# Experts written out, first row gather issued in the choosing stage, and tile 14's router logits ahead of tile 15's transposes

## The chip, the cores and the metric

The kernel runs on one core of a Trainium2 chip. The metric is the device time of one execution in microseconds (us), as the median of several runs. The core has five engines with instruction streams of their own, which wait for each other by semaphores: TensorE (PE in the profile: matrix products and transposes), VectorE (DVE), ScalarE (ACT), GpSimd (POOL) and SyncE (SP, which here only issues DMAs). GpSimd issues the indirect DMAs, which gather or scatter rows by a list of indices.

## The reference, cut to what matters

One encoder layer over a sequence of 2048 tokens of width 1024, in f32: a mixer of windowed attention and a bidirectional mLSTM, then cross-attention to 256 memory tokens, then a mixture of 16 experts in which each expert chooses its 256 tokens. Only the last step and its router are touched:

```
def expert_choice_ffn(h, w_router, b_router, w_gate, w_up, w_down):
    logits = h @ w_router + b_router                       # (tokens, 16)
    aff = softmax(logits, axis=-1)
    gval, idx = top_k(swapaxes(aff, 1, 2), C)              # C = 2*2048/16 = 256 tokens per expert
    xe = h[bidx, idx]
    hid = silu(xe @ w_gate) * (xe @ w_up)                  # per expert, 1024 -> 1024
    ye = (hid @ w_down) * gval[..., None]
    return zeros_like(h).at[bidx, idx].add(ye)
x = x + expert_choice_ffn(rmsnorm(x, norm_ffn_g), ...)
```

## The kernel before, in words

The program is a row of stages. Each is a block with one instruction stream per engine, written in order by hand; nothing is planned automatically. A stage ends with its semaphores cleared and a barrier of all engines, so no engine begins the next one before all have ended. The stages are the input projection, the mixer, the memory's keys and values, the token pass (`token_pass`), the choosing stage (`choose_tokens`) and the experts (`experts`).

**Precision.** Every operand of a large product is split into a high and a low part (ScalarE writes the high one, VectorE the difference), and a product is three matmuls: high by high, high by low, low by high.

**Token pass** (from line 1362). 16 tiles of 128 tokens. For each, TensorE projects the mixer's output, does the cross-attention and its output product (`add_memory`, line 1586), VectorE adds the residual into `x2`, takes its sum of squares (line 1779), GpSimd raises it to a power (line 1483), VectorE scales to `h3` (line 1786), SyncE writes `h3` to HBM. TensorE transposes `h3` (`turn_h3`, line 1596), ScalarE copies it to `h3T` (line 1698, two buffers, by parity of the tile), and TensorE multiplies it with the router's weights (`logits`, line 1605) into bank `acc[2]`, from which VectorE takes them (`take_logits`, line 1795). The work is skewed: in pass n of TensorE's loop, tile n is projected, tile n-1 goes through attention and `turn_h3`, and tile n-2 gets its logits, behind `turn_h3(n-1)`. VectorE's order in a pass is: add attention (n-1), scale h3 (n-1), take logits (n-2). Pass 16 has `turn_h3(15)` then `logits(14)`; pass 17 has only `logits(15)`. `acc[2]` also takes the first half of `add_memory`, so `logits(n)` waits for `x2_ready` beside `h3T_ready` and `logits_taken`. Behind the last logits come six small steps of VectorE and ScalarE (softmax over 16 experts), and the stage ends.

**Choosing stage** (from line 1893). VectorE and TensorE search each expert's threshold in 15 rounds, then find each token's slot. GpSimd meanwhile makes tables (lines 1943 to 1963), the last of them with `tables_made`; it has nothing to do after that. For the first two experts (`READY = 2`) the lists are made here: VectorE builds 16 one-hot tiles (`one_hots`, line 1866), TensorE sums them into a list (`sum_lists`, line 1873), VectorE keeps it (`keep_list`, lines 1880 to 1890, the last of which signals `idx_ready`). Expert e + 2's list is made inside the expert stage, beside expert e. SyncE loads the first half of expert 0's weights early on.

**Expert stage** (from line 2072). For each expert GpSimd copies its list to `now` (line 2148) and gathers its 256 rows of `h3` from HBM in two indirect DMAs to `xe` (line 2152). TensorE transposes them in four turns (line 2191), ScalarE writes `xh` (line 2257) and VectorE `xl` (line 2310). Then for f = 0 to 7 it does 48 gate and up products (line 2222, bank `pg`), and one step later 12 down products (line 2209, bank `py`); in the last four steps it also transposes the next expert's rows. ScalarE and VectorE split the weights (`guh`/`gul`, lines 2247 and 2299; `wdh`/`wdl`, lines 2253 and 2305) and compute silu and product (lines 2269 and 2322). At the end the result is scaled and GpSimd adds it to the output rows (line 2168, an indirect DMA that adds). SyncE loads the weights, 12 MB per expert, each piece when its buffer has been split. Experts 0 to 13 are a hardware loop of seven passes with two experts in its body, on TensorE, VectorE, ScalarE and GpSimd; SyncE's loads are a loop of 15 passes of one expert each; semaphore values, slices of the lists and weight addresses are worked out in registers from the loop's counter. Experts 14 and 15 are written out behind it. The lists of experts 2 to 15 are made in the loop (`has_list`). The core of it:

```
with eng.Fori(0, EXPERTS // 2 - 1) as i:
    for b in range(2):
        body(2 * i + b, b, False)
body(EXPERTS - 2, 0, False)
body(EXPERTS - 1, 1, True)
```

`p.hold(eng)` increments a semaphore that nothing waits for.

Of the kernel before, what the change touches and what calls it, by code (L numbers as in the profile page):

```python
# [7 lines left out]
U32 = mybir.dt.uint32  # L8
# [7 lines left out]
P = 128  # L16
D = 1024
KD = D // P
SEQ = 2048
TILES = SEQ // P  # L20
# [22 lines left out]
EXPERTS = 16  # L43
FF = 1024
CAP = 2 * SEQ // EXPERTS
# [529 lines left out]
def gate_terms(nc, a, k, s, t, r, wipes, loads):  # L575
# [6 lines left out]
    with Phase(nc, "gate") as p:  # L582
# [112 lines left out]
        def _(pe):  # L695
# [19 lines left out]
            pe.transpose(pC[:, 0:P], t["ei"][:], k["ident"][:]).then_inc(ei_turned, 1)  # L715


def steps_with_tail(eng, step):


    step(0, 0, 0, True, False)
    with eng.Fori(0, TILES // 2 - 2) as i:
        step(2 * i + 1, i, 1, True, True)
        step(2 * i + 2, i + 1, 0, True, True)
    for n in range(TILES - 3, TILES + 1):
        step(n, n // 2, n % 2, n < TILES, True)


def within(n, first, last):

    return not isinstance(n, int) or first <= n <= last

# [629 lines left out]
def token_pass(nc, a, k, s, out, mkT, mv, aff, w):  # L1362
# [5 lines left out]
    HALF = D // 2  # L1368
# [3 lines left out]
    with Phase(nc, "token") as p:  # L1372
# [119 lines left out]
        def _(pe):  # L1492
# [116 lines left out]
            for n in range(LAST + 3):  # L1609
                if n <= LAST:  # L1610
                    project_out(n, 0)
                if 1 <= n <= LAST + 1:
                    turn_weights(n - 1)
                if n <= LAST:
                    project_out(n, 1)
                if 1 <= n <= LAST + 1:
                    heads(n - 1)
                if n <= LAST:
                    turn_x1(n)
                if 1 <= n <= LAST + 1:  # L1620
                    add_memory(n - 1)
                if n + 1 <= LAST:
                    turn_mix(n + 1)
                if n <= LAST:
                    queries(n)
                if 1 <= n <= LAST + 1:
                    turn_h3(n - 1)
                if n <= LAST:
                    turn_queries(n)
                if n >= 2:  # L1630
                    logits(n - 2)
                if n <= LAST:
                    scores(n)
# [213 lines left out]
class Lists:  # L1847
# [5 lines left out]
    def __init__(self, p):  # L1853
        self.slot = p.sb("slot", [P, TILES * EXPERTS])
        self.slots = p.sb("slots", [P, CAP], BF16)
        self.val = p.sb("val", [P, EXPERTS, TILES, self.PARTS], BF16)
        self.idx = p.sb("idx", [P, CAP // P, EXPERTS], U32)
        self.gval = p.sb("gval", [P, CAP // P, EXPERTS])
        self.hot = p.sb("hot", [P, TILES, CAP], BF16)
        self.got = p.sb("got", [P, CAP // P, self.PARTS])  # L1860
        self.numf, self.gsum = p.sb("numf", [P, CAP // P]), p.sb("gsum", [P, CAP // P])

    def one_hots(self, dve, e, tiles):
# [28 lines left out]

def choose_tokens(nc, a, k, aff, ls, early):

# [6 lines left out]
    with Phase(nc, "choose") as p:  # L1901
# [32 lines left out]
        def _(pool):  # L1934
# [27 lines left out]
            then(pool.tensor_tensor(flat(rest2), flat(rest), val[:, :, :, 3], ALU.subtract))  # L1962
            pool.tensor_copy(val[:, :, :, 4], flat(rest2)).then_inc(m["tables_made"], 1)

        @block.tensor
# [106 lines left out]
def experts(nc, a, k, s, out, ls, gu, wd, views):  # L2072
# [12 lines left out]
    with Phase(nc, "moe") as p:  # L2085
        guh, gul = ([p.sb(f"{n}{f}", [P, 2, KD, P], F32R) for f in range(RING)] for n in ("guh", "gul"))
        wdh, wdl = ([p.sb(f"{n}{f}", [P, D], F32R) for f in range(2)] for n in ("wdh", "wdl"))
        xe = p.sb("xe", [P, TH, D])
        xh, xl = ([p.sb(f"{n}{b}", [P, KD, CAP], F32R) for b in range(2)] for n in ("xh", "xl"))
        gs, hid = p.pair("gs", [P, CAP]), p.pair("hid", [P, CAP])  # L2090
        hh, hl = p.pair("hh", [P, CAP], F32R), p.pair("hl", [P, CAP], F32R)
        ye = [p.sb(f"ye{h}", [P, D]) for h in range(TH)]
        now = [p.sb(f"now{b}", [P, TH], U32) for b in range(2)]
        pg = [p.ps(f"pg{b}", [P, 2, CAP]) for b in range(2)]
# [23 lines left out]

        @block.sync
        def _(sp):  # L2120
# [5 lines left out]
            def load(e, q, w_e, w_q):  # L2126
                at = slice(w_q * 2 * P, (w_q + 1) * 2 * P)

                sp.wait_ge(m["gul_ready"], e * FT + (4 + 2 * q + 2))
                p.hold(sp)  # L2130
                for x, v in enumerate((wg_v, wu_v)):
                    sp.dma_start(gu[q % 2][:, x], v[bass.ds(w_e, 1), :, :, at].rearrange("o p k f -> (o p) k f")).then_inc(gu_in[q % 2], 16)
                sp.wait_ge(m["wdl_ready"], e * FT + (4 + 2 * q + 2))
                p.hold(sp)
                sp.dma_start(wd[q % 2][:], wd_v[bass.ds(w_e, 1), :, 2 * w_q:2 * w_q + 2].rearrange("o p f d -> (o p) f d")).then_inc(wd_in[q % 2], 16)
# [8 lines left out]
        def _(pool):  # L2144
            pool.sem_inc(m["ye_sent"], 1)

            def gather(e, b):
                pool.tensor_copy(now[b][:], idx[:, :, bass.ds(e, 1)].rearrange("p h o -> p (h o)")).then_inc(m["now_ready"], 1)
                pool.wait_ge(m["now_ready"], e + 1)
                p.hold(pool)  # L2150
                for h in range(TH):
                    pool.indirect_dma_start(out=xe[:, h, :], out_offset=None, in_=s["h3"],
                                            in_offset=bass.IndirectOffsetOnAxis(ap=now[b][:, h:h + 1], axis=0)).then_inc(xe_in, 16)

            gather(0, 0)

            def body(e, b, last):
                pool.wait_ge(m["turned"], e * TURNS + TURNS)
                if not last:

                    pool.wait_ge(m["idx_ready"], e + 1 if has_list(e) else EXPERTS - ls.READY + 1)
                    p.hold(pool)
# [3 lines left out]
                p.hold(pool)  # L2166
                for h in range(TH):
# [7 lines left out]
            each(pool, body)  # L2175
            pool.wait_ge(xe_in, 16 * TH * EXPERTS)

        @block.tensor
        def _(pe):
# [3 lines left out]

            def turn(e, c):

                if c == 0:
                    pe.wait_ge(xe_in, e * (16 * TH) + 16 * TH)
                pe.wait_ge(m["xl_ready"], e * TURNS + c + 1)
# [3 lines left out]
                mm.then_inc(m["turned"], 1)  # L2192

            for c in range(TURNS):
                turn(0, c)

# [42 lines left out]
        def _(act):  # L2239
# [25 lines left out]
            def body(e, b, last):  # L2265
# [15 lines left out]
                for half in range(2):  # L2281
                    act.activation(ye[0][:, half * HALF:(half + 1) * HALF], py[half][:], ACT.Copy,
                                   scale=gval[:, 0, bass.ds(e, 1)]).then_inc(m["ye_act"], 1)

# [3 lines left out]
        def _(dve):  # L2288
# [30 lines left out]
            def body(e, b, last):  # L2319
# [22 lines left out]
                for half in range(2):  # L2342
                    dve.tensor_scalar(ye[1][:, half * HALF:(half + 1) * HALF], py[2 + half][:], gval[:, 1, bass.ds(e, 1)],  # L2343
                                      None, ALU.mult).then_inc(m["ye_dve"], 1)
# [16 lines left out]
def build(nc, a, out):  # L2361
    s = {n: nc.dram_tensor(f"scratch_{n}", shape, F32).ap() for n, shape in SCRATCH.items()}
    with Phase(nc, "keep") as keep, nc.allow_non_contiguous_dma(reason="gains and other small columns"):
# [19 lines left out]
        with Phase(nc, "lists") as held:  # L2383
# [8 lines left out]
            choose_tokens(nc, a, k, aff, ls, first)  # L2392
            experts(nc, a, k, s, out, ls, gu, wd, (wg_v, wu_v, wd_v))
# [23 lines left out]
```

## Time and profile before

| | us |
|---|---|
| median of 3 runs | 2827.33 |
| lowest, highest | 2822.58, 2831.45 |
| the profiled execution's own time | 2828.95 |
| its span | 2827.2 |

| engine | busy us | share |
|---|---|---|
| TensorE, matmul | 2596.5 | 92% |
| TensorE, weight load | 2315.0 | 82% |
| VectorE | 1369.7 | 48% |
| ScalarE | 1102.4 | 39% |
| GpSimd | 343.4 | 12% |

The profile is of one execution. The span runs from its first instruction to its last; times in it are us from its start. Busy TensorE is not TensorE at its peak, as products overlap. The mean granted clock of TensorE was 0.961 of full speed. The token pass ends at about 1573, the choosing stage runs from 1574 to 1628, the experts from 1629 to the end. A row of the timeline has the start, the time that the instruction or the run of like instructions took, the engine, the line, what it writes and reads, how many, and in brackets how long the engine stood idle before and what ended that. A row of the chain of waits in order of time has start, us and what; "issue" is time in which the engine waited for nothing that the profile shows. The granted clock is in shares of full speed: 1.00 is 2.4 GHz, 0.50 is 1.2 GHz.

### The profile page before, as it was taken

To read this page: it belongs to the slowest core of one execution; us is meant where nothing else is said; L and a number is where in the kernel's file an instruction comes from. 1 tells how busy PE (TensorE), PEld (TensorE's weight loads), DVE (VectorE), ACT (ScalarE), POOL (GpSimd) and SP (SyncE) were. 2 spreads that over 40 slices of the span, in tenths; PEclk is the share of its full clock that TensorE was granted. 3 is DMA by queue.
4 is the path that set the end of the run, shared out by engine and by line. 5 is a ranking of instruction groups with operands and counts; after the bars stand their busy time and mean duration, and the time that the engine had idled before them with its cause. 6 is when DMAs were issued, how large, how long until landed. Compare 5 with 4: busy or idle time off the path is not lost. (4 is left out here: it accounts for less than half of the span.)

```text
span 2827.2 us, 45546 instructions
## 1 busy us (share of the span) xinstructions
PE 2596.5 (92%) x17109; PEld 2315.0 (82%) x17109; DVE 1369.7 (48%) x2623; ACT 1102.4 (39%) x2150; POOL 343.4 (12%) x429
## 2 busy tenths in 40 slices
PE   7999999948999779999999289999999999999997
PEld 6887799937888658888887279898989998989996
DVE  6535600045666543333333755555555555555553
ACT  6533211125665443232332044444444444434442
POOL 2000000013343301111111111011010000010000
PEclk9999999978999889999999589999999999999998
DMA  5212111166676431111211256666656665656662
GB/s 172 86 64 68 56 57 62 46 165 206 174 182 172 118 135 60 60 60 69 81 60 38 104 164 209 199 206 208 209 180 209 195 211 187 208 181 201 208 210 71
DMA packets 295235, 392.32 MB, mean 139 GB/s; under 512 B 24192, under 2 KB 236160, under 8 KB 295040
## 3 DMA queue, kind: packets, MB, share of 16 engines
q1 hardware_dynamic: 285824, 355.96, 39.5%
q0 software_dynamic: 9216, 33.56, 4.9%
q8 instruction: 147, 2.41, 0.4%
q14 instruction: 48, 0.39, 0.0%
HBM read 324.19 MB, written 65.27 MB: 138 GB/s over the span
## 5 line engine op out<-in xcount | busy, mean ns | idle before, releaser
L2222 PE MATMUL moe_pg<-moe_xh,moe_guh 128*128 128x256 f32 x2048 | 587.1, 287 | 26.4 <-issue 21.8
L2222 PE MATMUL moe_pg<-moe_xl,moe_guh 128*128 128x256 f32 x2048 | 584.4, 285 | 0.0
L2222 PE MATMUL moe_pg<-moe_xh,moe_gul 128*128 128x256 f32 x2048 | 584.1, 285 | 0.0
L2222 PEld LDWEIGHTS moe_pg<-moe_xh,moe_guh 128*128 128x128 f32 x2048 | 397.7, 194 | 36.1 <-issue 31.7
L2222 PEld LDWEIGHTS moe_pg<-moe_xl,moe_guh 128*128 128x128 f32 x2048 | 397.9, 194 | 3.2
L2222 PEld LDWEIGHTS moe_pg<-moe_xh,moe_gul 128*128 128x128 f32 x2048 | 397.8, 194 | 0.0
L2299 DVE TENSOR_TENSOR moe_gul<-lists_gu,moe_guh 128x2048 fp32r<-128x2048 f32 x128 | 293.6, 2294 | 178.3 <-ACT moe_guh L2247 178.3
L2247 ACT ACTIVATE moe_guh<-lists_gu 128x2048 fp32r<-128x2048 f32 x128 | 243.2, 1900 | 57.3 <-PEq L2180 57.3
L2269 ACT ACTIVATE moe_gs<-moe_pg 128x256 f32<-128x256 f32 x128 | 49.2, 384 | 465.3 <-PE moe_pg L2222 465.2
L2209 PE MATMUL moe_py<-moe_wdh,moe_hh 128*128 128x512 f32 x512 | 205.1, 401 | 0.0
L2209 PE MATMUL moe_py<-moe_wdl,moe_hh 128*128 128x512 f32 x512 | 200.4, 391 | 0.0
L2209 PE MATMUL moe_py<-moe_wdh,moe_hl 128*128 128x512 f32 x512 | 199.9, 390 | 0.0
L2322 DVE TENSOR_TENSOR moe_hid<-moe_gs,moe_pg 128x256 f32<-128x256 f32 x128 | 53.9, 421 | 268.2 <-ACT moe_gs L2269 267.9
L316 PE MATMUL proj_pw<-proj_wl,proj_high 128*128 128x256 f32 (+1 forms) x640 | 179.5, 281 | 0.0
L316 PE MATMUL proj_pw<-proj_wh,proj_low 128*128 128x256 f32 (+1 forms) x640 | 179.2, 280 | 0.0
L316 PE MATMUL proj_pw<-proj_wh,proj_high 128*128 128x256 f32 (+1 forms) x640 | 178.8, 279 | 0.0
L2168 POOL DMA_INDIRECT out_x<-moe_ye,moe_now x32 | 51.1, 1597 | 951.0 <-DVE moe_ye L2343 946.1
L2305 DVE TENSOR_TENSOR moe_wdl<-lists_wd,moe_wdh 128x1024 fp32r<-128x1024 f32 x128 | 155.9, 1218 | 2.2 <-ACT moe_wdh L2253 2.2
L2253 ACT ACTIVATE moe_wdh<-lists_wd 128x1024 fp32r<-128x1024 f32 x128 | 133.9, 1046 | 1.5 <-PE moe_py L2209 1.5
L316 PEld LDWEIGHTS proj_pw<-proj_wh,proj_high 128*128 128x128 f32 x640 | 121.4, 190 | 0.2 <-issue 0.2
L316 PEld LDWEIGHTS proj_pw<-proj_wh,proj_low 128*128 128x128 f32 x640 | 121.5, 190 | 0.0
L316 PEld LDWEIGHTS proj_pw<-proj_wl,proj_high 128*128 128x128 f32 x640 | 120.7, 189 | 0.2 <-issue 0.2
(400 smaller groups left out, 5303.1 us busy)
## 6 DMA issues: line engine op xcount, KB each, us to landing
lists_gu<-in_w_exp_gate SPq DMA_DIRECT2D x64, 1024.0 KB, 5.3
lists_gu<-in_w_exp_up SPq DMA_DIRECT2D x64, 1024.0 KB, 7.9
lists_wd<-in_w_exp_down SPq DMA_DIRECT2D x64, 1024.0 KB, 4.9
proj_w<-in_w_in SPq DMA_DIRECT2D x11, 1024.0 KB, 6.1
scratch_wide<-proj_wide SPq DMA_DIRECT2D x64, 128.0 KB, 1.7
mix_qk<-scratch_qkT SPq DMA_DIRECT2D x16, 512.0 KB, 3.8
mix_nm<-scratch_negM SPq DMA_DIRECT2D x32, 256.0 KB, 6.3
mix_ei<-scratch_eiT SPq DMA_DIRECT2D x32, 256.0 KB, 7.1
```

The source lines that it names most:

```text
L316: mm = pe.matmul(bank[:, 0:cols], x[:, c, t * P:(t + 1) * P], y[b][:, c, at:at + cols], start=(c == 0 and n == 0), stop=(c == KD - 1 and n ...
L2168: pool.indirect_dma_start(out=out[0], out_offset=bass.IndirectOffsetOnAxis(ap=now[b][:, h:h + 1], axis=0), in_=ye[h][:], in_offset=None, c ...
L2209: mm = pe.matmul(py[2 * h + half][:], x[f % 2][:, rows], w[f % 2][:, at], start=(f == 0 and n == 0), stop=(f == FT - 1 and n == 2))
L2222: mm = pe.matmul(pg[f % 2][:, q, :], w[f % RING][:, q, c, :], x[b][:, c, :], start=(c == 0 and n == 0), stop=(c == KD - 1 and n == 2))
L2247: act.activation(guh[f % RING][:], gu[q % 2][:, :, :, f % 2 * P:(f % 2 + 1) * P], ACT.Copy).then_inc(m["guh_ready"], 1)
L2253: act.activation(wdh[f % 2][:], wd[q % 2][:, f % 2, :], ACT.Copy).then_inc(m["wdh_ready"], 1)
L2269: act.activation(gs[f % 2][:], pg[f % 2][:, 0, :], ACT.Silu).then_inc(m["gs_ready"], 1)
L2299: dve.tensor_tensor(gul[f % RING][:], gu[q % 2][:, :, :, f % 2 * P:(f % 2 + 1) * P], guh[f % RING][:].bitcast(F32), ALU.subtract).then_inc ...
L2305: dve.tensor_tensor(wdl[f % 2][:], wd[q % 2][:, f % 2, :], wdh[f % 2][:].bitcast(F32), ALU.subtract).then_inc(m["wdl_ready"], 1)
L2322: dve.tensor_tensor(hid[f % 2][:], gs[f % 2][:], pg[f % 2][:, 1, :], ALU.mult).then_inc(m["hid_ready"], 1)
```

## The change

The experts are written out: `each` calls the body 16 times on each engine, with plain numbers for semaphore values, slices and addresses. `has_list(e)` becomes a comparison and is true for experts 0 to 13 as before. The `hold` calls of the expert stage go.

The first expert's list is copied and its two gathers are issued by GpSimd at the end of its stream in the choosing stage, behind a wait for the first `idx_ready`; `xe`, `now` and the semaphore of these two gathers move to the tiles kept over both stages. TensorE waits for that semaphore at the head of the expert stage.

In the token pass `logits(14)` is issued ahead of `turn_h3(15)`. Two helpers that nothing calls are deleted.

```diff
@@ token_pass, TensorE's loop
+                if n == LAST + 1:
+                    logits(n - 2)
                 if 1 <= n <= LAST + 1:
                     turn_h3(n - 1)
                 if n <= LAST:
                     turn_queries(n)
-                if n >= 2:
+                if n >= 2 and n != LAST + 1:
                     logits(n - 2)
@@ Lists
+        self.now = [p.sb(f"now{b}", [P, CAP // P], U32) for b in range(2)]
+        self.xe = p.sb("xe", [P, CAP // P, D])
+        self.rows_in = p.sem("rows_in")
@@ choose_tokens, GpSimd
             pool.tensor_copy(val[:, :, :, 4], flat(rest2)).then_inc(m["tables_made"], 1)
+            pool.wait_ge(m["idx_ready"], 1)
+            then(pool.tensor_copy(ls.now[0][:], ls.idx[:, :, 0]))
+            for h in range(CAP // P):
+                pool.indirect_dma_start(out=ls.xe[:, h, :], out_offset=None, in_=s["h3"],
+                                        in_offset=bass.IndirectOffsetOnAxis(ap=ls.now[0][:, h:h + 1], axis=0)).then_inc(ls.rows_in, 16)
@@ experts
-        xe = p.sb("xe", [P, TH, D])
-        now = [p.sb(f"now{b}", [P, TH], U32) for b in range(2)]
+        xe, now = ls.xe, ls.now
         def each(eng, body):
-            with eng.Fori(0, EXPERTS // 2 - 1) as i:
-                for b in range(2):
-                    body(2 * i + b, b, False)
-            body(EXPERTS - 2, 0, False)
-            body(EXPERTS - 1, 1, True)
+            for e in range(EXPERTS):
+                body(e, e % 2, e == EXPERTS - 1)
         def has_list(e):
-            return not isinstance(e, int)
+            return e + ls.READY < EXPERTS
@@ experts, SyncE
-            with sp.Fori(0, EXPERTS - 1) as e:
+            for e in range(EXPERTS - 1):
                 for q in range(FT // 2):
                     load(e, q, e if q < 2 else e + 1, (q + 2) % (FT // 2))
@@ experts, SyncE's load(), and alike on the other engines
-                p.hold(sp)
-                    sp.dma_start(gu[q % 2][:, x], v[bass.ds(w_e, 1), :, :, at].rearrange("o p k f -> (o p) k f")).then_inc(gu_in[q % 2], 16)
+                    sp.dma_start(gu[q % 2][:, x], v[w_e:w_e + 1, :, :, at].rearrange("o p k f -> (o p) k f")).then_inc(gu_in[q % 2], 16)
@@ experts, GpSimd
-            gather(0, 0)
+            pool.sem_inc(m["now_ready"], 1)
@@ experts, TensorE
-            def turn(e, c):
-                if c == 0:
-                    pe.wait_ge(xe_in, e * (16 * TH) + 16 * TH)
+            def turn(e, c, first=False):
+                if c == 0 and not first:
+                    pe.wait_ge(xe_in, e * (16 * TH))
...
+            pe.wait_ge(ls.rows_in, 16 * TH)
             for c in range(TURNS):
-                turn(0, c)
+                turn(0, c, first=True)
```

## Rows read from the trace of the kernel before

**Rows 1.** The page's chain that ended last, by engine; shares of the span.

```profile
PE 37%; issue 2%; ACT 1%; DVE 1%; DMA 0%; POOL 0%; DVEq 0%; ACTq 0%; POOLq 0%
```

**Rows 2.** The chain in order of time, expert starts: start us, us, what.

```profile
1643.23 11.77 PE moe_pg L2222 x96
1714.51 11.77 PE moe_pg L2222 x96
1785.57 2.89 issue
1788.46 13.07 PE moe_pg L2222 x96
...
2526.33 14.32 PE moe_pg L2222 x96
2600.16 11.78 PE moe_pg L2222 x96
2671.28 11.78 PE moe_pg L2222 x96
2741.49 11.77 PE moe_pg L2222 x96
```

**Rows 3.** Window, TensorE: us, busy (count), granted clock, DMA share, GB/s.

```profile
1789.00:1790.00 1.00, 1.00 (x7) 0.50 1.09 369
```

**Rows 4.** DMA by queue in expert 1's period, 1715 to 1785: packets, MB, share.

```profile
q8 instruction: 5, 0.08, 0.5%
```

**Rows 5.** Timeline, token pass's end: start, us, engine, line, operation, names, [idle before, releaser].

```profile
1537.91 1.86 PE L1605 MATMUL token_acc<-token_w_r,token_h3T 128*128 128x16 f32 x16
...
1560.88 1.97 PE L1596 MATMUL token_pt<-keep_ident,token_h 128*128 128x128 f32 x8 [4.26 <-DVE token_h L1786]
1562.64 3.44 PE L1605 MATMUL token_acc<-token_w_r,token_h3T 128*128 128x16 f32 x16
1562.88 0.60 ACT L1698 ACTIVATE token_h3T<-token_pt 128x512 f32<-128x512 f32 x1 [0.20 <-PE token_pt L1596]
1566.57 3.56 PE L1605 MATMUL token_acc<-token_w_r,token_h3T 128*128 128x16 f32 x16 [0.50 <-DVE keep_aff L1795]
```

**Rows 6.** Two short gaps of TensorE: windows and the timeline.

```profile
1544.30 0.66 PE L1561 MATMUL token_pt<-keep_ident,gates_w_raw 128*128 128x128 f32 x4 [2.72 <-POOL gates_w_raw L1470]
1546.00:1546.50 0.50, 0.50 (x4) 0.50 0.00 0
...
1559.50:1560.00 0.50, 0.00 (x0) 0.50 0.01 0
```

**Rows 7.** Timeline across the seam between choosing and experts.

```profile
1622.54 0.17 DVE L1890 CAST lists_idx<-lists_numf 128x2 uint32<-128x2 f32 x1
1622.62 3.22 DVE L1866 TENSOR_SCALAR lists_hot<-lists_slots,lists_slot 128x256 bf16<-128x256 bf16 x16
1627.61 0.17 DVE L1890 CAST lists_idx<-lists_numf 128x2 uint32<-128x2 f32 x1
1628.93 0.19 POOL L2148 COPY moe_now<-lists_idx 128x2 uint32<-128x2 uint32 x1 [44.26 <-POOLq L69]
1630.06 1.26 POOL L2152 DMA_INDIRECT moe_xe<-scratch_h,moe_now  x1 [0.94 <-POOL moe_now L2148]
1630.99 2.29 DVE L2299 TENSOR_TENSOR moe_gul<-lists_gu,moe_guh 128x2048 fp32r<-128x2048 f32 x1 [3.21 <-ACT moe_guh L2247]
1631.61 2.49 POOL L2152 DMA_INDIRECT moe_xe<-scratch_h,moe_now  x1 [0.30 <-issue]
1637.39 1.97 PE L2191 MATMUL moe_pt<-keep_ident,moe_xe 128*128 128x128 f32 x8 [10.49 <-DMA moe_xe<-scratch_h,moe_now]
1639.17 0.69 DVE L2310 TENSOR_TENSOR moe_xl<-moe_pt,moe_xh 128x512 fp32r<-128x512 f32 x1 [5.89 <-ACT moe_xh L2257]
```

**Rows 8.** Timeline, VectorE's one-hots beside GpSimd's copy in expert 7.

```profile
2169.02 1.07 DVE L1866 TENSOR_SCALAR lists_hot<-lists_slots,lists_slot 128x256 bf16<-128x256 bf16 x5
2169.98 0.19 POOL L2148 COPY moe_now<-lists_idx 128x2 uint32 x1 [6.92 <-DMA out_x<-moe_ye,moe_now]
```

More of the change, by code:

```diff
@@ L715, in _ @@
             pe.transpose(pC[:, 0:P], t["ei"][:], k["ident"][:]).then_inc(ei_turned, 1)
[L718 to L731, printed above, removed]
 def mixer(nc, a, k, s, t, early, room, gate_room):
@@ L1890, in keep_list, with choose_tokens @@
         dve.tensor_copy(column(self.idx), self.numf[:]).then_inc(m["idx_ready"], 1)
-def choose_tokens(nc, a, k, aff, ls, early):
+def choose_tokens(nc, a, k, s, aff, ls, early):
     N = TILES * EXPERTS
@@ L2129, in load @@
                 sp.wait_ge(m["gul_ready"], e * FT + (4 + 2 * q + 2))
-                p.hold(sp)
                 for x, v in enumerate((wg_v, wu_v)):
-                    sp.dma_start(gu[q % 2][:, x], v[bass.ds(w_e, 1), :, :, at].rearrange("o p k f -> (o p) k f")).then_inc(gu_in[q % 2], 16)
+                    sp.dma_start(gu[q % 2][:, x], v[w_e:w_e + 1, :, :, at].rearrange("o p k f -> (o p) k f")).then_inc(gu_in[q % 2], 16)
                 sp.wait_ge(m["wdl_ready"], e * FT + (4 + 2 * q + 2))
-                p.hold(sp)
-                sp.dma_start(wd[q % 2][:], wd_v[bass.ds(w_e, 1), :, 2 * w_q:2 * w_q + 2].rearrange("o p f d -> (o p) f d")).then_inc(wd_in[q % 2], 16)
-            with sp.Fori(0, EXPERTS - 1) as e:
+                sp.dma_start(wd[q % 2][:], wd_v[w_e:w_e + 1, :, 2 * w_q:2 * w_q + 2].rearrange("o p f d -> (o p) f d")).then_inc(wd_in[q % 2], 16)
+            for e in range(EXPERTS - 1):
                 for q in range(FT // 2):
@@ L2147, in gather @@
             def gather(e, b):
-                pool.tensor_copy(now[b][:], idx[:, :, bass.ds(e, 1)].rearrange("p h o -> p (h o)")).then_inc(m["now_ready"], 1)
+                pool.tensor_copy(now[b][:], idx[:, :, e:e + 1].rearrange("p h o -> p (h o)")).then_inc(m["now_ready"], 1)
                 pool.wait_ge(m["now_ready"], e + 1)
-                p.hold(pool)
                 for h in range(TH):
@@ L2161, in body @@
                     pool.wait_ge(m["idx_ready"], e + 1 if has_list(e) else EXPERTS - ls.READY + 1)
-                    p.hold(pool)
                     gather(e + 1, 1 - b)
@@ L2165, in body @@
                 pool.wait_ge(m["ye_dve"], 2 + e * 2 + 2)
-                p.hold(pool)
                 for h in range(TH):
@@ L2175, in _ @@
             each(pool, body)
-            pool.wait_ge(xe_in, 16 * TH * EXPERTS)
+            pool.wait_ge(xe_in, 16 * TH * (EXPERTS - 1))
         @block.tensor
@@ L2282, in body @@
                     act.activation(ye[0][:, half * HALF:(half + 1) * HALF], py[half][:], ACT.Copy,
-                                   scale=gval[:, 0, bass.ds(e, 1)]).then_inc(m["ye_act"], 1)
+                                   scale=gval[:, 0, e:e + 1]).then_inc(m["ye_act"], 1)
             each(act, body)
@@ L2342, in body @@
                 for half in range(2):
-                    dve.tensor_scalar(ye[1][:, half * HALF:(half + 1) * HALF], py[2 + half][:], gval[:, 1, bass.ds(e, 1)],
+                    dve.tensor_scalar(ye[1][:, half * HALF:(half + 1) * HALF], py[2 + half][:], gval[:, 1, e:e + 1],
                                       None, ALU.mult).then_inc(m["ye_dve"], 1)
@@ L2391, in build @@
                 first += [(gu[q][:, 0], wg_v[0, :, :, at]), (gu[q][:, 1], wu_v[0, :, :, at]), (wd[q][:], wd_v[0, :, 2 * q:2 * q + 2])]
-            choose_tokens(nc, a, k, aff, ls, first)
+            choose_tokens(nc, a, k, s, aff, ls, first)
             experts(nc, a, k, s, out, ls, gu, wd, (wg_v, wu_v, wd_v))
```

## The prediction, made before the change was run

> **What bounds the kernel now.** I read the chain of waits first. Its shares by engine [rows 1] give TensorE 37% of the span and no other engine more than 1%; the reader is to see there that "issue", time in which the engine waited for nothing visible, has 2%, some 60 us. Then I followed the chain in order of time through the expert stage, reading where each expert's first 96 products (line 2222) begin [rows 2]. Expert 0 to expert 1 is 1714.51 - 1643.23 = 71.28 us. Expert 1 to 2 is 1788.46 - 1714.51 = 73.95, with a piece "issue" of 2.89 us just ahead of expert 2, and then 96 products that take 13.07 us, where they take 11.77 in experts 0 and 1. The same shows at all six places where the two-expert loop body goes back to its head (ahead of experts 2, 4, 6, 8, 10, 12), up to 14.32 us for the 96 products of expert 12. It does not show where the loop is left (2600.16 to 2671.28, 71.12 us), nor between the two experts already written out, 14 and 15 (70.21 us; they make no list). So TensorE is the bound of the stage, and its only visible slack is at the jump back. A window of one us shows why the products behind the stall are slow: the granted clock is 0.50 there, the lower level (1.2 GHz), while the engine is fully busy [rows 3]. Last I read the timelines around the two seams that the change touches: the end of the token pass [rows 5] and the end of the choosing stage [rows 7].
>
> **Part 1, the experts written out.** Removed: six jumps back, on every engine, and the register arithmetic behind waits and addresses. From expert 0's first product to expert 14's the trace has 2671.28 - 1643.23 = 1028.05 us for 14 periods. Written out, I expect each to be the period that the trace has for its straight piece with a list, 71.12 us: 14 x 71.12 = 995.68. Saved: 32.37 us. With the 71.28 of expert 0 to 1 instead it is 30.1; I take the first, because the 0.16 between them stands ahead of expert 14 as "issue" that has shrunk, what a register computation less would look like. Per jump that is about 5 us: some 3 to 4 of standstill, 1.3 to 2.5 of products at half clock.
> What could be late next? Weights: SyncE's loads do not end a wait of TensorE anywhere in the chain of the stage, and experts 0, 1 and 14 ran at 71.1 to 71.3 us with the same 12 MB each. ScalarE, VectorE and GpSimd also lose their loops, and all are idle for a good part of each expert. The price of writing out is code: 12 more experts' worth has to be read once each. But the instruction queue already moves 5 packets in expert 1's period, inside the loop [rows 4]: the loop body is read again on each pass. So the traffic stays, and what goes is only that it comes too late at the jump. I cost the longer program at 0 inside the span; above zero its bound is a stall as at the jumps at each expert (rival 4). SyncE (whose loop of 15 single experts goes too) and GpSimd issue the same DMAs in the same order.
>
> **Part 2, last but one tile's logits first.** Now TensorE, done with the last tile's memory output, stands 4.26 us until VectorE has scaled h3 (line 1786), then transposes h3 (1.97 us), then does logits of tile 14 (1562.64), then of tile 15, from 1566.57 for 3.56 us [rows 5]. Tile 14's logits need nothing of tile 15's h3: its h3T was there, and the first half of x2, the other thing they wait for, is added before the last memory products end. Moved up, they start at 1556.62 and fit into the gap (1.86 us for the same 16 pieces at full clock). VectorE takes them only behind its scaling of h3, which ends at 1560.8, long before tile 15's need its bank. The new last wait is ScalarE's second copy of h3T, done at 1562.88 + 0.60 = 1563.48. So tile 15's logits start at about 1563.54 instead of 1566.57: 3.0 us. Everything behind them is a chain of small VectorE and ScalarE steps and moves with them.
> Bound from above: the clock. After 4.26 us of standstill it was 0.50 from 1559.5 on [rows 6], so transposes and logits ran slow (1.97 and 3.56 us; 1.86 us for logits at full clock). With the gap cut to 1560.88 - 1558.48 = 2.4 us it may stay up, and logits alone would give 1.7 us more, the transposes ahead of them 0.8: 5.5 in all. Nearest row: a gap of 2.72 us ahead of 1544.30, behind which the clock was 0.50 at 1546.0 [rows 6]. So I take the low clock, 3.0; nothing less, since the order alone gives it.
>
> **Part 3, first gather in the choosing stage.** Now GpSimd copies the list at 1628.93, issues two gathers, and TensorE starts on the rows at 1637.39, after a wait of 10.49 us; the time from copy to rows is 8.46 us [rows 7]. The first list, however, was ready at 1622.54 + 0.17 = 1622.71. From there the same 8.46 us end at 1631.2, beside the making of list 1 (until 1627.8) and the seam between the stages. What is then late: GpSimd has its last descriptor issued 1631.61 + 2.49 - 1628.93 = 5.17 us after the copy, i.e. at 1628.0 where VectorE ends at 1627.8, so the seam comes about 0.2 us later, and with it ScalarE's and VectorE's splitting of the first weights: gul, 1630.99 + 2.29 = 1633.28, becomes 1633.5. VectorE is in order, so the first xl, now at 1639.17, starts at 1633.5 instead of at about 1633.1 which the rows would allow. Saved 1639.17 - 1633.5 = 5.7 us; the rest of the chain to the first product (4.06 us) is unchanged. What is added on GpSimd is one wait (idx_ready) with only the copy and gathers behind it, and the tables, which others need, are ahead of it.
> Not shown in the trace: GpSimd making descriptors while VectorE builds one-hots (16 in 3.22 us, 1622.62 to 1625.84). Bound: at worst it gets nothing done until they end, then all shifts by 3.1 us and 2.6 are saved; were VectorE held up instead, for the whole 1.26 + 2.49 us of issuing, the seam would be 3.75 later and 2.0 saved. The nearest row is a GpSimd copy that began inside such a one-hot burst: 0.19 us, as everywhere [rows 8]. So I take no delay, 5.7. The other end is 6.2 (all of 1628.93 - 1622.71).
> A rule that speaks against this part: the Trainium skill, "SBUF — State Buffer", section "Who interferes with whom", says that a VectorE operation in a two-port mode (16-bit tensor_scalar is one) and a GpSimd operation lock each other out for a whole instruction, and “SBUF: two separate sides” on the same page adds that GpSimd cannot write DMA descriptors meanwhile. By that rule part 3 saves nearer 2.6 than 5.7, and the copy of rows 8 would be too short a case to show it; it is rival 1.
>
> **Sum.** 32.4 + 3.0 + 5.7 = 41.1 us. The profiled execution took 2828.95 us (span 2827.2, 1.75 around it, left alone): 2787.8. It stands 1.6 us above the median of the three runs (2827.33), from which the sum gives 2786.2. Forecast: 2787.
>
> **Rivals.**
> 1. GpSimd is locked out while the one-hots run. For: the burst lies exactly on the 3.2 us in which it now works. Against: rows 8. Saved 38.0: 2790.
> 2. The clock stays up through the short gap at the end of the token pass. For: the gap is shorter than any here behind which it fell. Against: 2.72 us was enough. 2.5 more: 2785.
> 3. The stall is not the jump's: something comes every second expert, such as the scatter's traffic, and it stays. Against: the scatter comes every expert, and the loop's exit has no stall. Only parts 2 and 3 remain, 8.7 us: 2819.
> 4. Slower: the written-out code is read too late. One mechanism, at TensorE's instruction fetch: each of the 15 expert boundaries would cost what a jump costs, 30.3 / 6 = 5.05 us (30.3: 885.65 us from expert 1 to 13 less 12 x 71.28). That is 75.7 us for 30.3 that go: 2828 + 75.7 - 30.3 - 8.7 = 2865. It decides from 41.1 / 15 = 2.7 us a boundary. For: fetch packets and weights share the DMA engines, which were full at the jumps (share 1.09). Against: experts 0, 1, 14 and 15, all read straight on, show none.
> A mild form of the clock could also hurt: if the clock is not up by the first product of expert 0 (the 11.77 us of its first 96 products say that it was), it costs up to 14.32 - 11.77 = 2.5 us; that is in the range.
>
> **How the numbers follow.** Forecast 0.60, rival 1 0.20, rival 2 0.12, rival 3 0.05, rival 4 0.03. All but the last two are far faster. Within 0.3% (8.5 us, about what can be told from no change) is part of rival 3. So faster 0.95, same 0.02, slower 0.03. Range: rival 2 less the spread of the runs (2822.6 to 2831.5, about 4 us each side), 2781; rival 1 and a late clock plus the same, 2795. Rivals 3 and 4 stay out.
>
> **What would show it.** Right: expert starts 71.1 us apart throughout, no "issue" piece ahead of experts 2, 4, ... 12, granted clock 1.00 from expert 0 to 15, and 11.8 us for every first 96 products; logits of tile 14 inside the gap and tile 15's 3.0 us after the transposes begin or less; the first wait of line 2191 for the rows down from 10.5 to about 2 us after the seam. Wrong: any expert period over 72 us; an "issue" wait inside an expert; GpSimd's copy or gathers stretched beside one-hots, or one-hots stretched beside them; the seam more than 0.5 us later behind list 1 than now.

## The result, and the profile after

| | before | changed kernel |
|---|---|---|
| median, us | 2829.39 (4 runs, the 3 of the table above and one more, 2822.58 to 2832.05) | 2794.53 (4 runs, 2791.28 to 2797.89) |
| profiled execution, us | 2828.95 | 2793.16 |
| its span, us | 2827.2 | 2791.4 |

The ratio is 0.9881, with a 95% interval of 0.9858 to 0.9903: 33.7 us less (27 to 40). The forecast was 2787 and 2781 to 2795; the time lies at the upper edge of that range, and the 40.3 us forecast against 2827.33 lie just beyond the far end of what the interval allows. The two profiled executions differ by 35.8 us, where the sum had 41.1.

The chain of waits by engine (shares of the span), to lay beside [rows 1]: "issue" falls from 2% to 1%, and VectorE rises from 1% to 2%.

```profile
PE 38%; DVE 2%; ACT 1%; issue 1%; POOL 0%; DVEq 0%; POOLq 0%; PEldq 0%; ACTq 0%
```

The chain in order of time, expert starts (start us, us, what), to lay beside [rows 2]:

```profile
1637.34 13.73 PE moe_pg L2208 x96
1710.42 11.78 PE moe_pg L2208 x96
1781.55 11.78 PE moe_pg L2208 x96
...
2635.27 11.78 PE moe_pg L2208 x96
2705.51 11.78 PE moe_pg L2208 x96
```

There is no piece "issue" ahead of experts 2, 4, ... 12 any more, and the starts from expert 1 to 14 lie 71.12 to 71.18 us apart. But expert 0's first 96 products take 13.73 us where they took 11.77. Windows of the changed kernel (us, TensorE busy and count, granted clock, DMA share, GB/s) show why: full activity at half clock, until the clock rose within the window from 1641 to 1642.

```profile
1638.00:1639.00 1.00, 1.00 (x7) 0.50 0.87 127
1641.00:1642.00 1.00, 1.00 (x7) 0.61 0.67 235
```

The end of the token pass, timeline, to lay beside [rows 5]; the last row is VectorE taking tile 15's logits.

```profile
1556.92 1.85 PE L1589 MATMUL token_acc<-token_w_r,token_h3T 128*128 128x16 f32 x16
1561.34 1.97 PE L1580 MATMUL token_pt<-keep_ident,token_h 128*128 128x128 f32 x8 [2.57 <-DVE token_h L1772]
1563.35 0.60 ACT L1684 ACTIVATE token_h3T<-token_pt 128x512 f32<-128x512 f32 x1 [0.20 <-PE token_pt L1580]
1564.05 3.57 PE L1589 MATMUL token_acc<-token_w_r,token_h3T 128*128 128x16 f32 x16 [0.73 <-issue]
1567.65 0.17 DVE L1781 TENSOR_TENSOR keep_aff<-token_acc,token_b_r 128x16 f32<-128x16 f32 x1 [6.28 <-PE token_acc L1589]
```

Tile 14's logits (1556.92) stand in the gap. TensorE still waits 2.57 us for h3, and both the transposes (1.97 us) and the last logits (3.57) run as slowly as before.

The seam between choosing and experts, timeline, to lay beside [rows 7]; in the middle a window with the columns TensorE, TensorE's loads, VectorE, ScalarE, GpSimd busy (count), granted clock, DMA share, GB/s.

```profile
1620.03 0.17 DVE L1879 CAST lists_idx<-lists_numf 128x2 uint32<-128x2 f32 x1
1620.11 3.39 DVE L1855 TENSOR_SCALAR lists_hot<-lists_slots,lists_slot 128x256 bf16<-128x256 bf16 x16
1620.27 0.19 POOL L1954 COPY lists_now<-lists_idx 128x2 uint32<-128x2 uint32 x1 [38.12 <-DVE lists_idx L1879]
1620.76 1.34 POOL L1956 DMA_INDIRECT lists_xe<-scratch_h,lists_now  x1 [0.31 <-POOL lists_now L1954]
1622.40 1.06 POOL L1956 DMA_INDIRECT lists_xe<-scratch_h,lists_now  x1 [0.30 <-issue]
1625.28 0.17 DVE L1879 CAST lists_idx<-lists_numf 128x2 uint32<-128x2 f32 x1
1627.00:1627.50 0.50, 0.00 (x0) 0.00 (x0) 0.00 (x0) 0.00 (x0) 0.00 (x0) 0.50 0.10 41
1629.06 1.91 ACT L2233 ACTIVATE moe_guh<-lists_gu 128x2048 fp32r<-128x2048 f32 x1 [59.87 <-PEq L2165]
1629.47 1.94 PE L2176 MATMUL moe_pt<-keep_ident,lists_xe 128*128 128x128 f32 x8 [4.89 <-DVEq L2275]
1631.01 2.29 DVE L2285 TENSOR_TENSOR moe_gul<-lists_gu,moe_guh 128x2048 fp32r<-128x2048 f32 x1 [5.55 <-ACT moe_guh L2233]
1633.22 1.28 DVE L2296 TENSOR_TENSOR moe_xl<-moe_pt,moe_xh 128x512 fp32r<-128x512 f32 x2
1633.96 1.97 PE L2176 MATMUL moe_pt<-keep_ident,lists_xe 128*128 128x128 f32 x8 [2.54 <-DVE moe_xl L2296]
```

GpSimd starts 0.07 us after the first list is there and has issued both gathers by 1623.46. The last of their traffic is in the window of 1627.0 to 1627.5. VectorE has its second list at 1625.45. Yet ScalarE's first instruction of the expert stage comes at 1629.06, 3.6 us later, where before it came 1.3 us after VectorE's end (1629.05 against 1627.61 + 0.17). The rows were there about 2 us before TensorE started on them (1629.47).

Where the 35.8 us are, each from two milestones in the two traces: the token pass reached its last memory product 0.5 us later (1556.69 against 1556.22; nothing there was changed, and over all traces of this study that point varies from 1553.5 to 1561.0); from there to VectorE's taking of tile 15's logits 10.96 us instead of 13.96 (3.0 saved); from there to the first `xl` 65.57 instead of 68.99 (3.4 saved); to expert 0's first product 4.12 instead of 4.06; expert 0 to expert 14 997.93 instead of 1028.05 (30.1 saved, which are 32.1 less the 2.0 of the slow products); 0.2 lost behind it.

### The profile page after: what moved, and what is told of

It reads as the page before. It is cut to its first block and busy times, and to the rows that moved or that the text cites. A ratio compares the mean times of both kernels' runs of the same rounds, so it can differ in the third digit from the quotient of the medians.

```text
span 2791.4 us, 43659 instructions
## 1 busy us (share of the span) xinstructions
PE 2586.3 (93%) x17109; PEld 2304.4 (83%) x17109; DVE 1370.4 (49%) x2623; ACT 1093.9 (39%) x2144; POOL 327.9 (12%) x429
## 5 line engine op out<-in xcount | busy, mean ns | idle before, releaser
L2153 POOL DMA_INDIRECT out_x<-moe_ye,lists_now x32 | 51.1, 1597 | 957.2 <-DVE moe_ye L2329 952.3
```

Of the source, the lines that this page charges most:

```text
L2153: pool.indirect_dma_start(out=out[0], out_offset=bass.IndirectOffsetOnAxis(ap=now[b][:, h:h + 1], axis=0), in_=ye[h][:], in_offset=None, c ...
```

## Experiments

Left open by the two traces were: whose jump it was; what holds the seam; what makes the first products slow; and whether a version can have all three.

### Part 1 alone

All of the expert loop's diff, with the gather and the logits where they were.

> Part 1 alone: the experts are written out on every engine; the gather stays in the expert stage and the logits keep their place. Theory: the six stalls at the jumps and the products at half clock behind them go, and nothing comes in their place. Expert 0 to expert 14 takes 14 x 71.12 = 995.7 us (1028.0 before), so 32 us less in all, about 2797 on 2829. The clock is up at expert 0's first products as in the kernel before (11.8 us for the first 96), since the order ahead of them is the same. Rival: the 96 products of 13.73 us at expert 0 in the changed kernel come from the written-out code itself; then they show here too, and the stretch takes about 998 us.

Measured: 2797.97 us (2796.78 to 2805.45), ratio 0.9903 (0.9879 to 0.9926). In its profile expert 0 to 14 takes 2638.51 - 1642.61 = 995.90 us, expert 0's first 96 products 11.78, and the seam is 1.3 us (VectorE's list ends at 1627.20, ScalarE starts at 1628.47). The chain has these expert starts:

```profile
1642.61 11.78 PE moe_pg L2200 x96
2638.51 11.77 PE moe_pg L2200 x96
```

Theory held, rival not: written-out code by itself does not make the first products slow, and part 1 by itself is 32.15 us.

### Parts 2 and 3, loop kept

> Parts 2 and 3 without part 1: tile 14's logits first, the first gather in the choosing stage, the loop kept. Theory: the end of the last logits comes 3.0 us earlier counted from the last memory product, the first xl of expert 0 comes 5.9 us earlier than before, the seam between the stages (from the last list's end on VectorE to ScalarE's first weight split) grows from 1.3 to 3.6 us because GpSimd's gathers must land before the barrier opens, and expert 0's first 96 products take 13 to 14 us. In all 2829 - 5.9 + 2 = about 2825, which is hard to tell from no change. Rival: the seam's growth comes from the written-out program (its first code is read later); then it stays at 1.3 us here, and the first xl comes about 8 us earlier.

Measured: 2820.84 us (2816.98 to 2825.52, 10 runs), ratio 0.9974 (0.9963 to 0.9985), about 6 to 7 us less, a little more than I expected. Last memory product to last logits 10.96 us; first 96 products 13.68 us; the seam is 1631.28 - 1627.83 = 3.45 us; expert 0 to 14 takes 1027.85. The first `xl` comes 76.38 us after the last memory product, where before it came 82.95 after: 6.6 us earlier, where 5.9 were expected.

```profile
1631.28 1.91 ACT L2257 ACTIVATE moe_guh<-lists_gu 128x2048 fp32r<-128x2048 f32 x1 [59.73 <-PEq L2189]
1639.72 13.68 PE moe_pg L2232 x96
```

So the longer seam and the slow products are there with parts 2 and 3, loop or no loop.

### Only TensorE written out, and all but TensorE

```diff
 # e3_tensor_only, in before
         def has_list(e):
-            return not isinstance(e, int)
+            return not isinstance(e, int) or e + ls.READY < EXPERTS
 # TensorE's stream
-            each(pe, body)
+            for e in range(EXPERTS):
+                body(e, e % 2, e == EXPERTS - 1)
```

> Only TensorE's experts are written out; VectorE, ScalarE, GpSimd keep the loop of two experts and SyncE its loop of one. Theory: the stall is in TensorE's own fetch at its own jump, so nearly all of the 32 us go: expert 0 to expert 14 in 996 to 998 us. Rival: another engine's jump is what TensorE waits for (it is only not shown as a wait), and the stretch stays near 1028 us, or at least keeps 1 to 3 us at every second expert.

> The reverse: every engine's experts written out but TensorE's, which keep the loop of two. Theory: six stalls of 3 to 4 us at TensorE's jumps with half clock behind them stay, expert 0 to expert 14 in about 1026 to 1028 us. Rival (another engine's jump): the stalls go and it takes about 997 us.

Measured, one execution each: 2794.72 us with only TensorE written out, 2827.49 with all but TensorE (before: 2827.21, median of 13). Expert 0 to 14 takes 995.93 and 1028.84 us. Expert 0's and expert 14's start in the chain, with only TensorE written out:

```profile
1641.03 11.77 PE moe_pg L2222 x96
2636.96 11.77 PE moe_pg L2222 x96
```

TensorE's waits in the expert stage (engine, line, releaser: us in total, times, longest), with all but TensorE:

```profile
PE moe_pg L2200 <- issue: 22.0, 6, 5.0
```

Six standstills, 22.0 us, with no releaser; in the other kernel none, though VectorE, ScalarE, GpSimd and SyncE still jump back there. So the whole of part 1 is in TensorE's own stream, and writing out the other four engines brought nothing that these traces show (995.93 against 995.90 us). Writing it out takes away the jump and the register arithmetic of TensorE's waits together, and no run takes away one alone; the six standstills stood at the six jumps and nowhere else. The Trainium skill, "Runtime: NRT & Kernel Launch", section "Instruction fetch mechanics", says that a taken branch to code outside the window held forces a fetch before execution goes on; by that rule the standstill is such a fetch, and where it stands agrees. No row here names the fetch as its cause: the profile shows a standstill behind the jump, on the engine that jumps.

### What holds the seam: two more gathers, or one less

The first kernel issues two further gathers of the same rows into a place that nothing uses; the second issues only one of the two in the choosing stage and the other at the head of the expert stage.

```diff
 # e5_gather_twice, behind the two gathers of the choosing stage
+            for h in range(CAP // P):
+                pool.indirect_dma_start(out=ls.ye[h][:], out_offset=None, in_=s["h3"],
+                                        in_offset=bass.IndirectOffsetOnAxis(ap=ls.now[0][:, h:h + 1], axis=0)).then_inc(ls.spare_in, 16)
 # e6_half_gather
-            for h in range(CAP // P):
+            for h in range(1):
                 pool.indirect_dma_start(out=ls.xe[:, h, :], ...
```

> The changed kernel, with the choosing stage's two gathers followed by two more of the same rows into a spare place, which nothing uses. GpSimd's issuing ends some 2.6 us later (about 1626.1), the last landing comes some 2.5 to 3 us later (1627.4 to about 1630). Theory: the barrier between the stages opens 1.5 us after the last landing of a GpSimd gather, so ScalarE's first split starts at about 1631.5 instead of 1629.1, and all moves by 2.5 us. Rival: the barrier follows GpSimd's issuing (its last instruction ends at 1623.5 in the changed kernel) or VectorE's end (1625.4) by 1.2 us or more; 1626.1 would still leave the split at about 1629.

> The changed kernel with only the first of the two gathers in the choosing stage; the second is issued at the head of the expert stage. Theory: the only landing ahead of the barrier comes at about 1625.3, VectorE ends at 1625.4, so the seam shrinks to the 1.3 us of the kernel before: ScalarE's first split at about 1626.7 instead of 1629.1. Rows complete at about 1627 + 5.5 = 1632.5, so the first xl is about 1634. Rival (the seam is longer because of the gather's issuing or of the written-out program): the split stays at about 1629.

Measured, one execution each: 2798.69 and 2795.01 us. The kernel with two more gathers: GpSimd's last issue, the last window with much of their traffic and the last with any, ScalarE's first split.

```profile
1627.72 0.94 POOL L1960 DMA_INDIRECT lists_ye<-scratch_h,lists_now  x1 [0.30 <-issue]
1632.00:1632.50 0.50, 0.00 (x0) 0.50 0.78 320
1632.75:1633.00 0.25, 0.00 (x0) 0.50 0.05 16
1634.51 1.91 ACT L2237 ACTIVATE moe_guh<-lists_gu 128x2048 fp32r<-128x2048 f32 x1 [62.64 <-PEq L2169]
```

With one gather less: GpSimd's only issue, a late window of its traffic and the last with any, VectorE's last list, ScalarE's first split.

```profile
1625.05 1.34 POOL L1956 DMA_INDIRECT lists_xe<-scratch_h,lists_now  x1 [0.31 <-POOL lists_now L1954]
1628.50:1629.00 0.50, 0.00 (x0) 0.50 0.78 320
1629.00:1629.25 0.25, 0.00 (x0) 0.50 0.26 98
1629.41 0.17 DVE L1879 CAST lists_idx<-lists_numf 128x2 uint32<-128x2 f32 x1
1630.87 1.91 ACT L2235 ACTIVATE moe_guh<-lists_gu 128x2048 fp32r<-128x2048 f32 x1 [57.41 <-PEq L2167]
```

Counted from the first list's last instruction, ScalarE starts 9.0 us after it in the changed kernel and 11.8 with two more gathers. GpSimd had issued all of them at 1628.66, 5.9 us before ScalarE; by the rival the start would have been some 4.5 us earlier than it was. With one gather less its landing is over before VectorE ends, and the seam is 1630.87 - 1629.58 = 1.3 us as before. In the four traces with both gathers or more under way (the one with two more gathers, the changed kernel twice, the one with the loop kept) the expert stage starts 1.5 to 1.8 us after the last of their traffic, as far as windows of a quarter of a us can tell. Those four alone would also fit a fixed delay of 5.4 to 5.9 us behind the end of GpSimd's last issue; but with one gather the start comes 1630.87 - 1626.39 = 4.5 us behind it, and 1.6 to 1.9 us behind the last traffic. So the barrier at the stage's end does not open before the landing of the indirect DMAs that GpSimd has issued, although no instruction written there waits for them. What in it does so (the clearing of the semaphores, or something else at the end of the stage) was not told apart.

The last kernel also has its clock up in time (first 96 products 11.77 us), its turns coming closer together (the second pair 0.55 us behind the first, not 2.5).

### TensorE kept busy

```diff
 # token pass, behind logits(14)
+                    for _ in range(18):
+                        pe.transpose(po[:, 0, :], mkT[:, 0, 0:P], k["ident"][:])
 # choosing stage, behind the last list's sums
+            for _ in range(10):
+                pe.transpose(pa[:, 0:P], k["upper"][:], k["ident"][:])
 # experts, behind turns 1 and 3 of expert 0
+                for _ in range({1: 9, 3: 5}.get(c, 0)):
+                    pe.transpose(py[0][:, 0:P], k["upper"][:], k["ident"][:])
```

> The changed kernel with transposes whose result nothing uses in TensorE's idle stretches: 18 in the gap at the end of the token pass, 10 behind the second list of the choosing stage, 9 between expert 0's second and third turn, 5 behind its fourth. Theory: the slow stretches are the clock's. With the gaps filled the clock stays at 1.00 behind the token pass (h3's 8 transposes 1.03 us instead of 1.97, tile 15's logits 1.86 instead of 3.57: 2.5 us) and is up at expert 0's first products (11.8 us instead of 13.7, and the turns ahead of them faster: 2 to 3 us). Together 4.5 to 5.5 us less than the changed kernel, about 2789. Rival: expert 0's first 96 products are slow for another reason (the table load of ScalarE that falls into them, or the DMA burst): they stay at 13.7.

Measured: 2787.63 us (2785.30 to 2790.73), ratio 0.9850 (0.9832 to 0.9869). Its timeline at the end of the token pass:

```profile
1561.35 2.16 PE L1613 MATMUL token_po<-keep_ident,gates_mkT 128*128 128x128 f32 x18
1564.08 1.09 PE L1580 MATMUL token_pt<-keep_ident,token_h 128*128 128x128 f32 x8 [0.56 <-DVE token_h L1774]
1566.02 1.93 PE L1589 MATMUL token_acc<-token_w_r,token_h3T 128*128 128x16 f32 x16 [0.84 <-issue]
```

The same transposes take 1.09 us and the same logits 1.93, with a granted clock of 1.00; last memory product to last logits is 8.56 us instead of 10.96. Expert 0's first 96 products take 11.78 us. From the last memory product to expert 1's start it is 148.72 us, in the changed kernel 153.73: 5.0 us less. Of the 5.0, 2.4 are gained up to the last logits and 2.6 behind them. Theory held. ScalarE's table load falls into the first products in both kernels (1639.32 and 1639.00) and is not their brake.

### List 1 in the head of the expert stage

```diff
 # choosing stage, TensorE and VectorE; GpSimd's gathers go back to the expert stage
-            for e in range(ls.READY):
+            for e in range(1):
 # experts, VectorE
+            ls.one_hots(dve, 1, range(TILES)).then_inc(m["hot_1"], 1)
             low_gu(0, 0)
+            dve.wait_ge(m["listed_1"], 1)
+            ls.keep_list(dve, {"got_taken": m["got_1"], "listing": m["listing_1"], "idx_ready": m["idx_ready"]}, 0, py[3], 1)
 # experts, TensorE
+            pe.wait_ge(m["hot_1"], 1)
+            ls.sum_lists(pe, py[3], 1).then_inc(m["listed_1"], 1)
```

> The experts written out and tile 14's logits first as in the changed kernel, but the choosing stage makes list 0 alone and ends; both first gathers are issued at the head of the expert stage, and list 1 is made there, beside them and ScalarE's first splits. Theory: the barrier then has no landing to wait for and opens 1.3 us after list 0 (at about 1621.4 on the changed kernel's scale), the rows are there 7.1 to 8.5 us later, and the first xl starts at 1630.2 to 1631.6 instead of 1633.2: 1.6 to 3.0 us less than the changed kernel, 2790 to 2792 by the median. Rival: list 1's one-hots now stand beside GpSimd's descriptor making and one lengthens the other by up to 3.2 us; then the first xl is no earlier than 1633.

Measured: 2791.38 us (2790.81 to 2795.00), ratio 0.9870 (0.9851 to 0.9889). Its timeline across the seam:

```profile
1622.22 3.27 DVE L1855 TENSOR_SCALAR lists_hot<-lists_slots,lists_slot 128x256 bf16<-128x256 bf16 x16 [1.54 <-PEq L69]
1622.66 1.26 POOL L2134 DMA_INDIRECT lists_xe<-scratch_h,lists_now  x1 [0.64 <-POOL lists_now L2131]
1624.21 0.98 POOL L2134 DMA_INDIRECT lists_xe<-scratch_h,lists_now  x1 [0.30 <-issue]
1631.59 0.69 DVE L2291 TENSOR_TENSOR moe_xl<-moe_pt,moe_xh 128x512 fp32r<-128x512 f32 x1 [3.15 <-ACT moe_xh L2239]
```

From the first list's last instruction to the first `xl` it is 1631.59 - 1620.51 = 11.1 us, in the changed kernel 1633.22 - 1620.03 = 13.2: 2.1 us less, within what was expected. The one-hots (3.27 us against 3.22 alone) and GpSimd's issuing (1.26 and 0.98) hardly touch each other. Expert 0's first 96 products take 13.50 us here.

### Both, and the changed kernel again

> The kernel with list 1 made in the head of the expert stage, and TensorE kept busy with transposes nobody uses: 18 behind tile 14's logits, 12 behind list 1's sums, 5 behind expert 0's fourth turn. Theory: the clock is up when the first rows come, so the turns take 1.0 us each pair and not 1.97, expert 0's first 96 products 11.8 and not 13.5, and h3's transposes and the last logits run at full clock: 2.4 + 1.7 + 1 to 2 = about 5 to 6 us less than the same without the filling (2791.4), 2785 to 2786, ratio to the kernel before 0.985. Rival: one part undoes the other (the extra transposes delay list 1's or the rows' turn), and it stays at 2789 or more.

> The changed kernel once more, beside the one above on the same chip. Both theories: 2791 to 2798 us, ratio to the kernel before 0.986 to 0.990, expert 0's first 96 products 13.5 to 13.9 us, seam of 3.6 us, expert 0 to 14 in 996 us plus the slow products' 2.

Measured side by side: 2786.90 us (2784.34 to 2788.97), ratio 0.9852 (0.9833 to 0.9871), and 2792.08 us (2789.67 to 2796.54), ratio 0.9875 (0.9855 to 0.9896). The expected 2785 to 2786 was nearly reached: the last logits came early and the first 96 products took 11.78 us, but against the theory expert 0's turns stayed at 1.97 us a pair, and the rows came 7.5 us after the second gather's issue instead of 5.6, with a thin tail of traffic; why is open. By the ratios this version and the one kept busy are alike, and their medians lie 4.5 to 7.6 us below the two of the changed kernel, though the intervals overlap. Both beat both kernels of the study by their medians.

The second profile of the changed kernel is as expected at expert 0 (first 96 products 13.78 us, seam 3.5 us, expert 0 to 14 in 997.94 us). At the end of the token pass its clock fell later:

```profile
1559.88 1.09 PE L1580 MATMUL token_pt<-keep_ident,token_h 128*128 128x128 f32 x8 [2.58 <-DVE token_h L1772]
1561.82 3.57 PE L1589 MATMUL token_acc<-token_w_r,token_h3T 128*128 128x16 f32 x16 [0.84 <-issue]
```

The transposes run at full clock (1.09 us, 1.97 in the first profile), the logits do not: 10.20 us from the last memory product to the last logits instead of 10.96. With the same program and the same gap the clock's fall can lie on either side of the transposes.

## Why the prediction was right or wrong

**Part 1, 32.4 us: right.** The period was forecast at 71.12 us and is 71.14; measured is 32.1. The stated reason held, the standstill at TensorE's jump back; the other engines' loops cost nothing on this path. Of rivals 3 and 4 nothing was seen.

**Part 2, 3.0 us: right** in the profiled execution (13.96 against 10.96). The low clock was the value taken, and there was some luck in that: rival 2's full-clock end was 5.5, TensorE kept busy gives 5.4, and the second profile of the same changed kernel 3.8.

**Part 3, 5.7 us: the step that failed.** Measured is 3.4. The step was "GpSimd has its last descriptor issued 1631.61 + 2.49 - 1628.93 = 5.17 us after the copy ... so the seam comes about 0.2 us later". I took GpSimd's issuing as all that the barrier would see of the gather. In fact GpSimd had issued both 3.2 us after its copy's start, and the last traffic came 6.7 to 7.2 us after it rather than 8.46; both were better than forecast, and the first was worth nothing, since the barrier waited for the landing. The seam grew by 2.3 us, and the split of the first weights behind it, which no longer had the rows' wait to hide in, set the first `xl`. The trace of before could not show this: no indirect DMA was under way at any seam near it. I gave the barrier no upper bound of that kind, and should have, for I had moved a DMA to the last place ahead of one. Of the signs of being wrong that the prediction names, three came: the seam more than 0.5 us later, the one-hots stretched (by 0.17 us) and an expert period over 72 us (expert 0's, 1710.42 - 1637.34 = 73.08).

**Rival 1, GpSimd locked out: wrong.** GpSimd's two issues beside the one-hots took 1.34 and 1.06 us (1.26 and 2.49 before, at the head of the expert stage); the one-hots took 3.39 us instead of 3.22. The Trainium skill, "SBUF — State Buffer", section "Who interferes with whom", says that whichever of the two engines issues first has the shared ports for its whole instruction. That may hold for each of the 16 short instructions, which no row here shows; the burst as a whole cost 0.17 us and not 3. The prediction said that the trace of before does not show descriptors made beside one-hots. It does, in experts 2, 4 and 8, with 0.97 us for the issue each time; here in expert 2:

```profile
1803.63 1.16 DVE L1866 TENSOR_SCALAR lists_hot<-lists_slots,lists_slot 128x256 bf16<-128x256 bf16 x5
1803.79 0.97 POOL L2152 DMA_INDIRECT moe_xe<-scratch_h,moe_now  x1 [0.30 <-issue]
```

These rows would have settled the rival beforehand. The long issue of [rows 7], 2.49 us, ran beside VectorE's split `gul` (1630.99 to 1633.28). The prediction carried it over to the new place, where the second issue took 1.06 us; in the version with list 1 in the head it took 0.98. My 2.6 us for that rival would have been nearer to the measured 3.4 than my 5.7, by another mechanism.

**The clock at expert 0: seen, and priced at nothing.** The prediction put "a mild form of the clock" into the range, at up to 2.5 us, and not into the sum. It was 2.0, in both profiles of the changed kernel. I had not worked out that the turns of expert 0 would now be spaced differently: the first pair starts as soon as the barrier opens, but the second has to wait for `xl`, which stands behind `gul`; so TensorE stands 2.54 us between them where it stood 0.56, and the clock comes up only during the first products. The upper end of the range, which was to hold this, is added up wrongly as well: rival 1's 2790, 2.5 for the clock and 4 for the spread are 2796.5, not 2795.

How far the runs bear this out: with the gap of 2.5 us the first 96 products were slow in four traces of four (13.68 to 13.93 us). With the gap of some 0.55 us they were at full clock in four (before, part 1 alone, only TensorE written out, half the gather), but slow in two (all but TensorE, 13.53; list 1 in the head, 13.50). In those four the clock rose already during the second pair of turns (1.58 to 1.72 us for eight transposes), in the two it did not (1.97). With filling they were at full clock in both, one of which has the narrow gap anyway. So a wide gap goes with slow products in every trace, which is too few to call it certain, and a kernel with the narrow one is not safe; what decides between the six was not found. That the products are slow by the clock is shown by the windows; that the wide gap is what keeps it low is borne out by one kernel alone, which has that gap and two other stretches ahead of the first products filled.

So the sum was 41.1 and the profiled difference 35.8: part 3 is 2.3 short, the clock 2.0, part 1 0.3, and 0.7 lie in stretches that were not changed. The median came out 7.5 us above the forecast; the 2.2 beyond this lie within the spread of the runs.

## What to carry to other kernels

Find the engine that bounds a loop and look for standstills without a releaser at its own jump: here they cost 5 us a jump, with half clock behind each, and writing out that engine's stream alone is enough. An indirect DMA issued by GpSimd just ahead of such a barrier of stages was not hidden beyond it: the barrier opened only behind its landing, so issue it early enough to land first, or behind the barrier, and move other work instead. And when a wait is shortened, work out anew what stands in the gaps of TensorE around it, since the clock that the next products get can hang on that.

## What the runs showed of the hardware that I had not expected

The expert stage started 1.5 to 1.8 us after the last traffic of GpSimd's gathers in four traces, with two or four of them and with and without the loop. An empty seam costs 1.3 us. Transposes that nobody uses, 42 of them, made the kernel 4.5 to 6.9 us faster than the changed one (2787.63 against 2792.08 and 2794.53 by the medians); in the work behind them at the end of the token pass the granted clock was 1.00. GpSimd's issue of a gather took 0.97 to 1.26 us in 21 of 32 cases in the trace of before and 1.83 to 3.07 in the other 11, all of which ran beside VectorE's split `gul`; three that lay wholly beside that split still took 0.98 to 1.03, and what makes the difference is open. And 12 more expert bodies of written-out code left no standstill: the two instruction queues moved 131 and 61 packets over the changed kernel's span, 147 and 48 before.
